# The samples' delta step moved into the paired prompt chunks, and retention's key rotation split in two

**Profiler page.** How to read it: one execution, slowest core, us unless ns; L and a number is a source line. 1 busy time by engine, 2 the same in 40 slices (tenths; PEclk the granted TensorE clock), 3 DMA queues, 4 the chain that set the end, 5 groups by cost and what they waited for, 6 DMA issues and landing times.

```text
span 2715.8 us, 53540 instructions
## 1 busy us (share of the span) xinstructions
PE 2561.3 (94%) x20173; PEld 2445.7 (90%) x20173; DVE 1367.9 (50%) x1379; ACT 542.0 (20%) x805; POOL 1677.4 (62%) x711
## 2 busy tenths in 40 slices
PE   8999998986599889999999999999999989999997
PEld 7999997984367779999999999998998979999997
DVE  4444337997744265444334444356566653444443
ACT  4222001003422112222012221012322221222101
POOL 5777776970011137777777777775555547777773
PEclk9999999996589779999999999999999989999998
DMA  4333334863347323333333323323233333233321
GB/s 121 93 90 92 97 81 131 249 195 116 113 135 229 113 78 89 90 93 96 90 108 93 90 88 102 87 81 119 90 115 117 91 100 93 86 93 93 100 85 63
DMA packets 472371, 290.99 MB, mean 107 GB/s; under 512 B 32785, under 2 KB 438411, under 8 KB 472270
## 3 DMA queue, kind: packets, MB, share of 16 engines
q1 hardware_dynamic: 411894, 229.54, 28.9%
q10 hardware_dynamic: 60384, 60.15, 7.5%
HBM read 273.50 MB, written 16.23 MB: 107 GB/s over the span
## 4 chain that ended last, share of the span: by engine, by line
PE 75%; DVE 10%; issue 5%; POOL 3%; DMA 2%; ACT 2%; DVEq 1%; ACTq 0%; SPq 0%; POOLq 0%
PE ACC L755 64%; PE ACC L970 3%; POOL WLO L693 2%; DMA RAW<-in_ab_w_in 1%; POOL WHI L690 1%; PE ACC L987 1%; DVE TB L2102 1%; DVE PROD L1673 1%; DVE TB L2004 1%; DVE SSR L2021 1%; PE ACC L1187 1%; PE ACC L1099 1%; PE ACC L963 1%; PE ACC L1083 1%; DVE XL L1575 0%
## 5 line engine op out<-in xcount | busy, mean ns | idle before, releaser
L690 POOL TENSOR_TENSOR WHI<-RAW,ZERO 128x1024 fp32r<-128x1024 f32 (+1 forms) x341 | 693.4, 2033 | 686.4 <-PE ACC L755 642.3
L693 POOL TENSOR_TENSOR WLO<-RAW,WHI 128x1024 fp32r<-128x1024 f32 (+1 forms) x341 | 954.2, 2798 | 48.1
L755 PE MATMUL ACC<-XH,WHI 128*128 128x260 f32 x4032 | 822.2, 285 | 9.8 <-POOL WLO L693 5.6
L755 PE MATMUL ACC<-XH,WLO 128*128 128x260 f32 x4032 | 812.7, 283 | 0.0
L755 PE MATMUL ACC<-XL,WHI 128*128 128x260 f32 x4032 | 811.3, 283 | 0.0
L755 PEld LDWEIGHTS ACC<-XH,WHI 128*128 128x128 f32 x4032 | 623.9, 189 | 29.4 <-issue 18.6
L755 PEld LDWEIGHTS ACC<-XH,WLO 128*128 128x128 f32 x4032 | 621.8, 189 | 0.0
L755 PEld LDWEIGHTS ACC<-XL,WHI 128*128 128x128 f32 x4032 | 620.7, 188 | 0.0
L755 PE MATMUL ACC<-HH,WHI 128*128 128x260 f32 x1408 | 284.2, 283 | 1.1 <-POOL WLO L693 1.1
L755 PE MATMUL ACC<-HH,WLO 128*128 128x260 f32 x1408 | 283.1, 282 | 0.0
L755 PE MATMUL ACC<-HL,WHI 128*128 128x260 f32 x1408 | 282.5, 282 | 0.0
(11 more groups left out here) (391 smaller groups left out, 2580.9 us busy)
## 6 DMA issues: line engine op xcount, KB each, us to landing
RAW<-in_ffn_w_gu SPq DMA_DIRECT2D x176, 512.0 KB, 3.9
RAW<-in_ffn_w_down SPq DMA_DIRECT2D x64, 704.0 KB, 4.7
KPAGES<-in_cache_fox_k ACTq DMA_DIRECT2D x96, 256.0 KB, 3.2
RAW<-in_c_w_in SPq DMA_DIRECT2D x48, 512.0 KB, 3.9
VPAGES<-in_cache_fox_v SPq DMA_DIRECT2D x72, 256.0 KB, 3.6
RAW<-in_ab_w_in SPq DMA_DIRECT2D x28, 512.0 KB, 4.4
VPAGES<-in_cache_fox_v ACTq DMA_DIRECT2D x56, 256.0 KB, 3.3
KPAGES<-in_cache_fox_k SPq DMA_DIRECT2D x32, 256.0 KB, 2.9
```

Source lines behind the costliest of these rows:

```text
L690: pool.tensor_tensor(WHI[:, slot, 0:nk, :], RAW[:, slot, 0:nk, :], ZERO[:, :].broadcast_to([P, nk, P]), ALU.add).then_inc(hi_split, 1)
L693: pool.tensor_tensor(WLO[:, slot, 0:nk, :], RAW[:, slot, 0:nk, :], WHI[:, slot, 0:nk, :].bitcast(F32), ALU.subtract).then_inc(split, 1)
L755: ins = pe.matmul(ACC[acc][:, n, 0:HALF], w[:, slot, k, :], a[:, k0 + k, n * HALF:(n + 1) * HALF], start=first and opens, stop=final and c ...
```

**Timings so far.**

| what | value |
|---|---|
| time, median of 3 | 2720.91 us (2718.78 to 2725.75) |
| profiled execution, own time | 2718.03 us |
| its span | 2715.8 us |
| PE (TensorE) busy | 94% of the span |
| POOL (GpSimd) busy | 62% |
| DVE (VectorE) busy | 50% |
| ACT (ScalarE) busy | 20% |
| mean granted TensorE clock | 0.959 of full speed |

**Reference program.**

```python
def gdn_chunk(S, xs):
    ...
    gc = jnp.cumsum(g, axis=-1)
    ...
    X = lax.linalg.triangular_solve(M, rhs, left_side=True, lower=True, unit_diagonal=True)
    u, w = X[..., :GDN_DV], X[..., GDN_DV:]
    v_new = u - jnp.einsum('bhck,bhkv->bhcv', w, S)
    attn = jnp.einsum('bhid,bhjd->bhij', q, k) * gam
    o = (jnp.einsum('bhck,bhkv->bhcv', q * jnp.exp(gc)[..., None], S)
         + jnp.einsum('bhij,bhjv->bhiv', attn, v_new))
    gl = gc[..., -1:]
    S_new = (S * jnp.exp(gl)[..., None]
             + jnp.einsum('bhck,bhcv->bhkv', k * jnp.exp(gl - gc)[..., None], v_new))
    return S_new, o.transpose(0, 2, 1, 3)

def gdn_mix(conv_in, z, a, b, conv_prev, S0, conv_w, A_log, dt_bias, norm_g):
    ...
    o, S_new = run_chunks(gdn_chunk, S0.astype(jnp.float32), (q, k, v, g, beta), GDN_CHUNK)
    o = rmsnorm(o, norm_g) * jax.nn.silu(z.reshape(Bn, L, GDN_HEADS, GDN_DV).astype(jnp.float32))
```

```python
def ret_chunk(S, xs, lg):
    ...
    inner = jnp.einsum('bhij,bhjv->bhiv', jnp.einsum('bhid,bhjd->bhij', q, k) * dmat[None], v)
    cross = jnp.einsum('bhck,bhkv->bhcv', q * jnp.exp(lg[:, None] * (i[None, :] + 1.0))[None, :, :, None], S)
    S_new = (S * jnp.exp(lg * C)[None, :, None, None]
             + jnp.einsum('bhck,bhcv->bhkv', k * jnp.exp(lg[:, None] * (C - 1.0 - i[None, :]))[None, :, :, None], v))
    return S_new, (inner + cross).transpose(0, 2, 1, 3)
```

**Change tried.** The samples' delta step is taken apart. Its reads, gates, corrected values, outputs and transposes go into the two pairs. A read now holds key and query of one head's samples as 32 stationary columns and streams four states of 128 columns; the four heads write four row strips of one bank. Small matmuls with chosen columns of the identity pick out each sample's rows. The outer products use four strips of 32 rows, one a head, with the values masked per sample, in two rounds of four samples; the rounds and their 32 updates stay behind the last pair, the second behind the value turns. ScalarE squares the outputs ahead of two small copies. SyncE issues the remaining output weights ahead of its wait for the stored states, and that wait moves from the output projection to the feed-forward behind it. In retention, VectorE takes the first product of the key's rotation, then the running chunk states, then the other two steps of the rotation.

```diff
+        READG = at("READG", [P, 2, 4 * P], mo_at + 4 * FOX_HEADS * TOK)
+        VMG = at("VMG", [P, DEC, P], mo_at + 4 * FOX_HEADS * TOK + 4 * 2 * 4 * P)
+        KT4G = SQ[:, 0:P]
+        KVG = SQ[:, P:3 * P].rearrange("p (j c) -> p j c", j=2)
+        KQG = SSQ[:, 0:P].rearrange("p (h c) -> p h c", h=GDN_HEADS)
+        QKP, EGS, W1, W2 = (SSQ[:, P + NJ * n:P + NJ * (n + 1)].rearrange("p (h b) -> p h b", h=GDN_HEADS) for n in range(4))
+        BEQ = SSQ[:, 2 * P:2 * P + 2 * NJ].rearrange("p (n j) -> p n j", n=2)
+        OWNG = SSQ[:, 3 * P - 32:3 * P - 32 + DEC]
+        GBD = SSQ[0:DEC, 3 * P:3 * P + 2 * NJ].rearrange("p (n h b) -> p n h b", n=2, h=GDN_HEADS)
+        OUTER_BANKS = (4, 5, 6, 2)
...
             sp.wait_ge(gl_dve.sem, gl_dve.value("s1", PAIRS - 1))
             store(gs_prompt[0, 0].rearrange("h k v -> k h v"), STATE[0][:, :, :])
+            sp.wait_ge(gs_dve.sem, gs_dve.value("u1"))
             for h in range(GDN_HEADS):
-                sp.wait_ge(gs_dve.sem, gs_dve.value(f"s{h}"))
                 store(gs_sample[0][:, h].rearrange("b k v -> k b v"), SS[:, h * DEC:(h + 1) * DEC, :])
+            with sp.Fori(1, KD // 2) as i:
+                load_out(i)
             sp.wait_ge(stored, 16 * stores[0])
             sp.sem_inc(gdn_stored, 1)
-            with sp.Fori(1, KD // 2) as i:
-                load_out(i)
             load_up(1)
...
+            def sample_read(r):
+                pe.wait_ge(ss_in, 16 * GDN_HEADS)
+                pe.wait_ge(gs_dve.sem, gs_dve.value("kq1"))
+                if r > 0:
+                    pe.wait_ge(gs_act.sem, gs_act.value(f"read{r - 1}"))
+                for h in range(GDN_HEADS):
+                    j = DEC * h + 4 * r
+                    ins = pe.matmul(bank(6)[32 * h:32 * (h + 1), :], KQG[:, h, :], SS[:, j:j + 4, :].rearrange("p b d -> p (b d)"),
+                                    start=True, stop=True)
+                gs_pe.done(ins, f"r{r}")
+
+            def sample_select():
+                pe.wait_ge(gs_act.sem, gs_act.value("read1"))
+                for b in range(DEC):
+                    pe.matmul(bank(6)[:, 16 * b:16 * (b + 1)], READG[:, b // 4, (b % 4) * P:(b % 4 + 1) * P], IDENT[:, b:P:DEC],
+                              start=True, stop=True)
+                pe.wait_ge(gs_dve.sem, gs_dve.value("bd1"))
+                pe.matmul(bank(6)[:, P:P + 2 * NJ], ONES[0:DEC, :], GBD.rearrange("p n h b -> p (n h b)"), start=True, stop=True)
+                gs_pe.done(pe.matmul(bank(6)[:, P + 2 * NJ:P + 3 * NJ], ONES[:, :], QKP.rearrange("p h b -> p (h b)"), start=True, stop=True), "sel")
+
+            def sample_tokens():
+                pe.wait_ge(gs_dve.sem, gs_dve.value("o3"))
+                for j in range(2):
+                    ins = pe.transpose(bank(6)[:, (2 + j) * P:(3 + j) * P], KVG[:, j, :], IDENT[:, :])
+                gs_pe.done(ins, "tok")
+
+            def sample_outer(r):
+                if r > 0:
+                    pe.wait_ge(gs_dve.sem, gs_dve.value(f"u{r - 1}"))
+                for h in range(GDN_HEADS):
+                    rows = slice(32 * h, 32 * (h + 1))
+                    ins = pe.matmul(bank(OUTER_BANKS[h]), KT4G[rows, :], VMG[rows, 4 * r:4 * r + 4, :].rearrange("p b d -> p (b d)"),
+                                    start=True, stop=True)
+                gs_pe.done(ins, f"out{r}")
...
                     level_x(n, 1)
                     values()
+                    if p == 0 and n in (3, 4):
+                        sample_read(n - 3)
+                    if p == 0 and n == 5:
+                        sample_select()
+                    if p == 1 and n == 1:
+                        sample_tokens()
...
+            pe.wait_ge(gl_dve.sem, gl_dve.value("s1", PAIRS - 1))
+            pe.wait_ge(gl_act.sem, gl_act.value("o1", PAIRS - 1))
+            pe.wait_ge(gs_act.sem, gs_act.value("kt"))
+            pe.wait_ge(gs_dve.sem, gs_dve.value("vm"))
+            sample_outer(0)
             pe.wait_ge(v_summed, NBLK)
             for h in range(FOX_HEADS):
                 for c in range(NBLK):
...
                     ins = pe.matmul(bank(7)[:, h * DEC + b:h * DEC + b + V_TILES], VSUM[:, c, h * P:(h + 1) * P], IDENT[:, h:P:32],
                                     start=c % 2 == 0, stop=c % 2 == 1)
             ins.then_inc(v_turned, 1)
-            pe.wait_ge(gl_dve.sem, gl_dve.value("s1", PAIRS - 1))
-            pe.wait_ge(gl_act.sem, gl_act.value("o1", PAIRS - 1))
-            pe.wait_ge(ss_in, 16 * GDN_HEADS)
-            pe.wait_ge(gs_dve.sem, gs_dve.value("qkp"))
-            for j in range(NJ):
-                ins = pe.matmul(bank(0)[:, 2 * j:2 * j + 2], SS[:, j, :], KQ[:, j, :], start=True, stop=True)
-            gs_pe.done(ins, "r")
-            for k, row in ((0, ROW_BETA), (1, ROW_GC)):
-                for h in range(GDN_HEADS):
-                    pe.matmul(bank(1)[:, k * NJ + h * DEC:k * NJ + (h + 1) * DEC], IDENT[:, row + h:row + h + 1].broadcast_to([P, P]),
-                              R[:, SEQ:TOK], start=True, stop=True)
-            gs_pe.done(pe.matmul(bank(1)[:, 2 * NJ:3 * NJ], ONES[:, :], QKP[:, :, :].rearrange("p h b -> p (h b)"), start=True, stop=True), "bc")
-            gs_pe.done(pe.transpose(bank(2)[0:NJ, 0:P], KC[:, :, :].rearrange("p h b -> p (h b)"), IDENT[:, :]), "kt")
-            pe.wait_ge(gs_dve.sem, gs_dve.value("a3"))
-            gs_pe.done(pe.transpose(bank(3)[0:NJ, 0:P], VN2[:, :, :].rearrange("p h b -> p (h b)"), IDENT[:, :]), "vt")
-            pe.wait_ge(gs_act.sem, gs_act.value("vt"))
-            for h in range(GDN_HEADS):
-                pe.wait_ge(gs_dve.sem, gs_dve.value(f"bd{h}"))
-                if h >= 2:
-                    pe.wait_ge(gs_dve.sem, gs_dve.value(f"s{h - 2}"))
-                for n in range(2):
-                    ins = pe.matmul(ACC[2 + h % 2][:, n, :], KTK[:, :], VBD[:, h % 2, 4 * n:4 * n + 4, :].rearrange("j b d -> j (b d)"),
-                                    start=True, stop=True)
-                gs_pe.done(ins, f"up{h}")
-
+            sample_outer(1)
             pe.wait_ge(go_act.sem, go_act.value("sq"))
             for j in range(GDN_HEADS):
                 for n in range(2):
                     ins = pe.matmul(ACC[0][0:NORM_ROWS, n, 0:HALF], row_select(j), SQO[:, j, n * HALF:(n + 1) * HALF],
                                     start=j == 0, stop=j == GDN_HEADS - 1)
             go_pe.done(ins, "sum")
-            pe.wait_ge(gs_dve.sem, gs_dve.value(f"s{GDN_HEADS - 1}"))
+            pe.wait_ge(gs_dve.sem, gs_dve.value("u1"))
...
+            def sample_read(r):
+                act.wait_ge(gs_pe.sem, gs_pe.value(f"r{r}"))
+                gs_act.done(act.activation(READG[:, r, :], bank(6), ACT.Copy), f"read{r}")
+
+            def sample_gates():
+                act.wait_ge(gs_pe.sem, gs_pe.value("sel"))
+                gs_act.done(act.activation(EGS.rearrange("p h b -> p (h b)"), bank(6)[:, P:P + NJ], ACT.Exp), "egs")
+                gs_act.done(act.activation(BEQ.rearrange("p n j -> p (n j)"), bank(6)[:, P + NJ:P + 3 * NJ], ACT.Copy), "beq")
+
+            def sample_tokens():
+                act.wait_ge(gs_pe.sem, gs_pe.value("tok"))
+                gs_act.done(act.activation(KT4G, bank(6)[:, 2 * P:3 * P], ACT.Copy), "kt")
...
+            act.wait_ge(gs_dve.sem, gs_dve.value("o3"))
+            act.wait_ge(gl_act.sem, gl_act.value("o1", PAIRS - 1))
+            go_act.done(act.activation(SQO[:, :, :], channels(GQ, GDN_HEADS), ACT.Square), "sq")
             act.wait_ge(fs_dve.sem, fs_dve.value("add"))
             fs_act.done(act.activation(MOH[:, 0:FOX_HEADS, SEQ:TOK], OS[:, :, :], ACT.Copy), "hi")
-            act.wait_ge(gs_pe.sem, gs_pe.value("bc"))
-            gs_act.done(act.activation(EGS[:, :, :].rearrange("p h b -> p (h b)"), bank(1)[:, NJ:2 * NJ], ACT.Exp), "egs")
-            gs_act.done(act.activation(BEQ[:, :, :].rearrange("p n j -> p (n j)"), bank(1, 3 * NJ), ACT.Copy), "beq")
-            act.wait_ge(gs_pe.sem, gs_pe.value("kt"))
-            gs_act.done(act.activation(KTK[:, :], bank(2)[0:NJ, 0:P], ACT.Copy), "kt")
-            act.wait_ge(gs_pe.sem, gs_pe.value("vt"))
-            gs_act.done(act.activation(VTK[:, :], bank(3)[0:NJ, 0:P], ACT.Copy), "vt")
-            act.wait_ge(gs_dve.sem, gs_dve.value("o3"))
-            go_act.done(act.activation(SQO[:, :, :], channels(GQ, GDN_HEADS), ACT.Square), "sq")
             act.wait_ge(go_pe.sem, go_pe.value("sum"))
             go_act.done(act.activation(halves(TA[0:NORM_ROWS, :]), ACC[0][0:NORM_ROWS, :, 0:HALF], ACT.Sqrt,
                                        bias=EPSC[0:NORM_ROWS, 0:1], scale=1.0 / P), "std")
             act.wait_ge(go_dve.sem, go_dve.value("gate"))
             go_act.done(act.activation(MOH[:, FOX_HEADS:, :], NRM[:, :, :], ACT.Copy), "hi")
-            act.wait_ge(gdn_stored, 1)
             norm_chunks(2)
             deviation(2)
+            act.wait_ge(gdn_stored, 1)
             up(1)
```

(98 more changed lines are left out.)

**After the run.** Run time went down by 1.0%.

The changed kernel takes 2692.49 us (median of four executions, 2685.75 to 2698.78) against 2719.90 us for the kernel before: a ratio of 0.9895, 95% interval 0.9873 to 0.9918. It is 27.4 us faster. The profiled execution took 2685.75 us, the fastest of the four; its span went from 2715.8 to 2683.5 us, 32.3 us less.

The account below looks back on a forecast made before the run. The prediction took a serial chain to bound the kernel where the change acts. Its terms summed as 2720.9 - 37 (behind the last chunk) + 6 (pairs) - 8 (retention) = 2682 us, range 2663 to 2702.

Parts of the forecast that it names:

- this term: Between last chunk and row sums: sample work leaves the serial chain, 8.5 us in place of 45.9, a gain of 37.
- the first half of the state updates: Behind the last chunk: the first round of updates takes 4.5 us, with the value turns beside it.
- the turns: Behind the last chunk: value turns of 3.75 us, running beside the first updates.
- The second outer products: Behind the last chunk: the second round of four outer products takes 1.5 us.
- the handover ahead of them: Behind the last chunk: handovers between engines take 1 us in all.
- The term that was mis-sized: the pairs: Paired chunks: added reads, selection, transposes and VectorE copies cost 6 us, 3 of matmuls and 3 of stalls.
- The rival with the clock: Inside the pairs: handovers idle TensorE, its clock falls, some 60 us of matmuls double, about 2740 us; chance of slower 0.03.
- Retention: Chunk states taken ahead of half a rotation clear TensorE's 11.1 us wait except in the last turn; gain 8 us.

**Why the prediction landed in its range, and where its sum was off.**

**The main cause.** The kernel got faster because the samples' delta step left the chain between the last prompt chunk and the row sums. That stretch shrank from 45.9 to 9.0 us in the traces, 36.9 us. The prediction had put 8.5 us in its place and a gain of 37; this term was right in size. Inside it errors cancelled. It let the first half of the state updates (4.5 us) set the time, with the value turns, 32 small matmul instructions that turn the summed values of the samples' attention, beside them; but the turns took 5.1 us instead of 3.75, at a granted clock of 0.69, and outlasted the updates' 4.2. The second outer products took 2.0 us at 0.50, not 1.5, while the first took 1.1 and the handover ahead of them 0.7, not 1.5 and 1. With retention's rotation put back whole, and so the change to the delta net alone, the kernel took 2697.96 us, a ratio of 0.9915 (0.9891 to 0.9939) to the kernel before.

**The term that was mis-sized: the pairs.** The prompt's four chunks run as two pairs, and the prediction charged 6 us for what the step adds to them, 3 of matmuls and 3 of stalls. The first pair grew from 68.8 to 86.1 us, 17.4 us. The added matmuls account for about 4.4 (two reads of 0.9, the selection of each sample's rows 1.9, the two small products 0.7 together), waits for 8.0, and matmuls at half speed for some 4.6. The prediction looked for the stalls in VectorE's copies, which were innocent (0.2 us each, and TensorE's wait for VectorE in the pair stayed at 0.8 us). What stalled was ScalarE. Its copy of the sample read waits for a late matmul of TensorE, and the loads of value pages that it issues, 3.5 us for four, stood behind that copy instead of filling the wait. The inversion's next copy came late three times, 8.0 us of TensorE waits where there had been none. With only the page loads put ahead of those copies the pair took 74.5 us and the kernel 2683.05 us, a ratio of 0.9847 (0.9823 to 0.9872) to the kernel before, where the change has 0.9895 (0.9873 to 0.9918): the intervals do not meet. So about 12 us were given back in the pair by the order of one engine's program. The 5.8 us that stay are the 4.4 of added matmuls and 1.4 for sixteen matmuls at half speed right behind the selection; that this is close to the 6 foretold is chance, since the 3 us of stalls in that figure were meant for something else. That ScalarE takes its instructions in strict order is also what the Trainium skill states (Perfetto Trace Analysis, section Tensor Engine Instruction (MATMUL, LD_WEIGHTS)); the trace agrees, with page loads issued at 809.62 us, right behind the copy of 808.95 us that had waited 6.06 us.

**The rival with the clock.** The strongest way to slower was that stalls in the pair would pull the granted clock to its lower level for 60 us. The mechanism was there on a small scale: behind the two waits over 3 us, eight matmuls took 2.08 us in place of 1.16, and the clock averaged 0.84 and 0.86 over the two stretches of 15 us after 815 us, where the kernel before has 1.00. It recovered within 4 us each time. With the page loads ahead of the copies the pair lost 11.6 us, of which 8.0 were waits; so the half-speed matmuls behind the waits were worth about 3.6 us, not 60. The dip behind the selection, where TensorE had not waited, stayed: 3.46 us for sixteen matmuls after 3.66.

**Retention.** The prediction gave 8 us to taking the chunk states ahead of half the key's rotation. In the trace retention became 9.3 us shorter; with the rotation whole again it took 406.4 us against 396.3, and TensorE waited 12.7 us for the states, against 2.6. An undisturbed turn went from 50.0 to 48.7 us. That the total came so near is partly luck: 3.2 of the 9.3 us are the last turn, 42.5 us after 45.7, which has the same waits in both traces and merely ran at a granted clock of 0.92 instead of 0.85 (with the rotation whole again it was 0.92 too); the six turns ahead of it gained only 4.8 (301.7 to 297.0). What the prediction did not see is the next wait in line: with the turns shorter, TensorE reaches the samples' states about as soon as their load lands. One late load cost 2.5 us of waiting and then some matmuls at the lower clock, so that two turns took 52.0 and 50.1 us. Issuing the load earlier took that wait away and brought the six turns to 292.7 us, 9.0 less than before; the stage as a whole still took 396.7 us, because its last turn was at a clock of 0.85 again.

**The sum.** The terms as traced are -36.9 for the stretch behind the last chunk, +17.6 for the two pairs and -9.3 for retention, about -29; some 3.6 us are small shifts elsewhere. The prediction had -37, +6 and -8. So the one large error is the 11.5 us of the pairs; retention's extra 1.3 us and the small shifts took 4.9 of them back, so that in the traces the forecast was some 7 us too hopeful. The forecast of 2682 us stands 10 us below the measured 2692.49, and not 7, mainly because the traced execution is the fastest of four, 6.7 us under their median; that these 10 us are nearly the pairs' error is chance. What stays open is why executions of the changed kernel differ by 13 us (2685.75 to 2698.78); the kernel before differed as much on one chip (2715.99 to 2729.32), and only the fastest of the four was traced. Two pieces that vary from trace to trace are a late load, 4.7 us over its two turns, and the last turn of retention, 42.5 or 45.8 us.

**What to carry to other kernels.**

Work that is moved into a busy stage is paid on the queues that it passes, not only on the bottleneck: ask for each engine what stands behind the new wait in its program, and put what needs no input, such as the issue of loads, ahead of it. Here that order alone was worth 11.6 us of a first pair of 86.1. When a wait on the chain is removed, look up what was hidden just behind it; here the state loads had some 9 us from issue to use and then 7.5, with landings of 4.4 to 8.5 us.

**What the runs showed of the hardware.**

The price of issuing from a computing engine: four page loads with their addresses read from a table kept ScalarE's queue for 3.48 us, 0.87 us a load, where the median time from issue to landing of one is 3.0 us. The Trainium skill (DMA: Bandwidth & Descriptors, section Issuing engines are not separate DMA queues) calls the time to initiate a DMA usually small relative to the DMA itself; here it is over a quarter of it, and the measurement decides.

Four strips side by side cost little more than one matmul. Four outer products on row strips of 32, each 512 columns wide, took 1.14 us on the chain at the first round (granted clock 1.00) and 2.02 at the second (0.50). In the kernel before, eight such products (sixteen instructions) one after the other took 14.31 us at 0.50, 1.8 us each. The two reads, four column strips by 512 columns and eight instructions each, took 0.90 us each. The Trainium skill (TensorEngine Tiling (Array Packing), section Key Properties) states that different tiles can work in parallel, and these rows agree.

Two waits, of 3.4 and 3.2 us, inside an otherwise busy stretch were followed by matmuls at half speed: 2.08 us for eight, where 1.16 is usual; behind a third of 1.4 us they took 1.16. A wait was not needed: right behind the selection and its two small products sixteen matmuls took 3.66 us where 2.05 is usual, and 3.46 in the kernel with the page loads first, where the granted clock is 1.00 from the start of the pair to the selection and 0.56 over these matmuls.
